# Forgetting attention in a decoder layer: the diagonal's mask as a selection on Pool instead of a product on TensorE

**Profiler page.** How to read it: one execution, slowest core, us unless ns; L and a number is a source line. 1 busy time by engine, 2 the same in 40 slices (tenths; PEclk the granted TensorE clock), 3 DMA queues, 4 the chain that set the end, 5 groups by cost and what they waited for, 6 DMA issues and landing times. The chain is left out here.

```text
span 2231.6 us, 33308 instructions
## 1 busy us (share of the span) xinstructions
PE 2068.5 (93%) x10408; PEld 968.5 (43%) x10409; DVE 1284.3 (58%) x1353; ACT 818.4 (37%) x1002; POOL 371.6 (17%) x336
## 2 busy tenths in 40 slices
PE   5999999989979999999997999949999999989997
PEld 2555454434433333333332555524444444444443
DVE  4974434400049889888997466663444444466562
ACT  3552222211135555555554222321333333345341
POOL 1000200000016423442252000011111111111211
PEclk9999999999989999999998999869999999999999
DMA  7331312141162444413430443235555555478763
GB/s 276 101 93 62 90 57 76 54 141 47 52 162 66 103 96 111 110 51 89 97 114 21 151 151 115 95 122 182 170 171 172 174 174 176 130 248 265 251 199 67
DMA packets 135314, 283.48 MB, mean 127 GB/s; under 512 B 12523, under 2 KB 45299, under 8 KB 135094
## 3 DMA queue, kind: packets, MB, share of 16 engines
q1 hardware_dynamic: 116784, 230.13, 32.6%
q0 software_dynamic: 12048, 43.60, 8.5%
q10 hardware_dynamic: 6390, 8.54, 1.1%
HBM read 218.93 MB, written 63.31 MB: 126 GB/s over the span
## 5 line engine op out<-in xcount | busy, mean ns | idle before, releaser
L1036 ACT ACTIVATE prob<-ring 128x1024 f32<-128x1024 f32 (+1 forms) x320 | 272.3, 894 | 197.3 <-PE ring L966 181.1
L1083 DVE TENSOR_TENSOR den<-den,prob 128x1024 f32<-128x1024 f32 (+3 forms) x256 | 324.8, 1269 | 34.2 <-ACT prob L1036 14.7
L980 PE MATMUL ops<-prob,v 128*64 128x512 f32 (+3 forms) x1280 | 272.5, 545 | 11.0 <-ACT prob L1036 8.3
L1726 ACT ACTIVATE act_g<-gps 128x512 f32<-128x512 f32 x40 | 23.9, 597 | 456.6 <-PE gps L1671 456.6
L1671 PE MATMUL gps<-o_hi,x_hi 128*128 x640 | 155.9, 388 | 10.6 <-DVE o_hi L1749 8.0
L1639 POOL DMA_INDIRECT out_dram<-ys,idx_to x39 | 62.6, 1604 | 538.7 <-DVE ys L1781 525.3
L1671 PE MATMUL ups<-o_lo,x_hi 128*128 x640 | 151.2, 379 | 0.0
L980 PEld LDWEIGHTS ops<-prob,v 128*64 128x64 f32 x1280 | 77.3, 136 | 142.9 <-issue 87.9
L465 PE MATMUL acc<-w_hi,u_hi 128*128 128x512 f16 x512 | 124.4, 387 | 0.0
L962 PE MATMUL ring<-t_lo,t_hi 128*128 128x512 f16 (+3 forms) x320 | 112.5, 354 | 10.6 <-PEq L87 10.6
L465 PE MATMUL acc<-w_hi,u_lo 128*128 128x512 f16 x512 | 121.7, 381 | 0.0
(11 more groups left out here) (324 smaller groups left out, 3458.6 us busy)
## 6 DMA issues: line engine op xcount, KB each, us to landing
t_hi<-in_moe_w_gate_dram SPq DMA_DIRECT2D x16, 2048.0 KB, 9.2
t_lo<-in_moe_w_up_dram SPq DMA_DIRECT2D x16, 2048.0 KB, 14.4
down_stage<-in_moe_w_down_dram SPq DMA_DIRECT2D x16, 2048.0 KB, 7.7
ada_rows<-in_ada_w_dram SPq DMA_DIRECT2D x64, 256.0 KB, 2.8
w_stage<-in_fox_w_in_dram SPq DMA_DIRECT2D x12, 1024.0 KB, 9.0
vt<-in_x_dram SPq DMA_DIRECT2D x16, 512.0 KB, 4.7
s_v<-vt ACTq DMA_DIRECT2D x32, 256.0 KB, 2.0
v<-s_v SPq DMA_DIRECT2D x8, 1024.0 KB, 12.2
```

The source lines that it names most:

```text
L980: mm = nc.tensor.matmul(ops[c % 2][rows, w0:CH], v[sl][:, j, rows], prob[i % NPROB][:, a, w0:CH], start=(j == 0), stop=(i == last_of[c]), ...
L1036: nc.scalar.activation(prob[n % NPROB][:, :, w0:CH], ring[r % NRING][:, :, w0:CH], ACT.Exp).then_inc(exp_done, 1)
L1083: nc.vector.tensor_tensor(d, d, pr, ALU.add).then_inc(den_step, 1)
```

**Starting point.**

| | before |
|---|---|
| median of 3 runs | 2233.41 us (2233.15 to 2233.45) |
| the profiled execution's own time | 2233.38 us |
| its span in the profile | 2231.6 us |
| PE busy | 2068.5 us (93%) |
| DVE busy | 1284.3 us (58%) |
| ACT busy | 818.4 us (37%) |
| POOL busy | 371.6 us (17%) |
| mask products (L964), 128 columns | 256, median 217 ns each |
| attention's mask products run from | 630.3 to 1208.1 us |

**Task.**

```python
def masked_softmax(s, mask):
    s = jnp.where(mask, s, NEG_INF)
    m = jnp.max(s, axis=-1, keepdims=True)
    e = jnp.where(mask, jnp.exp(s - m), 0.0)
    den = jnp.maximum(jnp.sum(e, axis=-1, keepdims=True), TINY)
    return e / den, (m + jnp.log(den))[..., 0]
...
    def block(i, qi, ci):
        s = jnp.einsum('bhqd,bhkd->bhqk', qi, k).astype(jnp.float32) * scale
        s = s + ci[..., None] - cum[:, :, None, :]
        qpos = i * Q_BLOCK + jnp.arange(Q_BLOCK)
        p, _ = masked_softmax(s, kpos[None, :] <= qpos[:, None])
        return jnp.einsum('bhqk,bhkd->bhqd', p.astype(v.dtype), v)
```

**Patch.** The product with the mask is taken out of the scores. A diagonal tile's exponential is now followed by `affine_select` on Pool, which writes 0 into the 128 columns of both heads where the key is later than the query. The weighing products and the row sums of such a tile wait for the semaphore `masked` instead of `exp_done`. Pool's row products keep their arithmetic, but are dealt out over the chunks of their own pair (two before the masks of chunk 1, two before those of chunk 2, four before those of chunk 3; in the first pair three and five), and the modulation's place moves from step 25 to step 33 of a pair.

```diff
--- before.py
+++ after.py
@@ -827,6 +827,7 @@
         rows_in, gain_in, wo_in = m.sem("rows_in2"), m.sem("gain_in2"), m.sem("wo_in")
         ada_times, ada_summed, mod_ready, mod_scaled = (m.sem(n) for n in ("ada_times", "ada_summed", "mod_ready2", "mod_scaled2"))
         filled, mod_ps, exp_done, pv_done, den_step = (m.sem(n) for n in ("filled", "mod_ps2", "exp_done", "pv_done", "den_step"))
+        masked = m.sem("masked")
         den_out, o_out, inv_ready, o_ready, oh_ready, ol_ready = (
             m.sem(n) for n in ("den_out", "o_out", "inv_ready", "o_ready", "oh_ready", "ol_ready"))
         av = ada_w[0].rearrange("(k p) n -> p k n", p=P)
@@ -840,7 +841,7 @@
         LAG = 4
         HIGH = LAG + 5
         den_after = {min(last_of[c] + LAG, NS - 1): c for c in range(NC - 1)}
-        mod_after = {pair * PER + (25 if pair else 37): pair for pair in range(PAIRS)}
+        mod_after = {pair * PER + (33 if pair else 37): pair for pair in range(PAIRS)}
 
         items, slot_of = [], {}
         for i in range(0, NS + 2, 2):
@@ -862,6 +863,16 @@
             _, qc, j = steps[i]
             return max(0, j - TPC * qc) * P
 
+        diagonal = [i for i, (_, qc, j) in enumerate(steps) if j >= TPC * qc]
+        mask_of = {i: n for n, i in enumerate(diagonal)}
+
+        def weights_ready(eng, i):
+
+            if i in mask_of:
+                eng.wait_ge(masked, FROM + mask_of[i] + 1)
+            else:
+                eng.wait_ge(exp_done, FROM + i + 1)
+
         def fills(r):
 
             return sum(kind != "mod" for kind, _ in items[:r + 1])
@@ -910,20 +921,35 @@
             @block.gpsimd
             def _(pool):
 
+                def ada_row(pair, k):
+                    n = pair * KT + k
+                    rows = ada[:, n % NAS]
+                    pool.wait_ge(ada_in[n % NAS], FROM + 16 * (n // NAS + 1))
+                    if k == 0:
+
+                        pool.wait_ge(mod_ps, FROM + pair)
+                        nc.gpsimd.tensor_tensor(ada_sum[:, :], rows, cond[:, 0:1].broadcast_to([P, CH]), ALU.mult).then_inc(ada_times, 1)
+                    else:
+                        nc.gpsimd.tensor_tensor(rows, rows, cond[:, k:k + 1].broadcast_to([P, CH]), ALU.mult).then_inc(ada_summed, 1)
+                        pool.wait_ge(ada_summed, FROM + pair * (KT - 1) + k)
+                        pool.wait_ge(ada_times, FROM + n)
+                        nc.gpsimd.tensor_tensor(ada_sum[:, :], ada_sum[:, :], rows, ALU.add).then_inc(ada_times, 1)
+
+                def mask(i):
+                    w0 = left(i)
+                    tile = prob[i % NPROB][:, :, w0:w0 + P]
+                    pool.wait_ge(exp_done, FROM + i + 1)
+                    nc.gpsimd.affine_select(out=tile, in_=tile, compare_op=ALU.is_ge, fill=0.0, base=0,
+                                            pattern=[[0, 2], [1, P]], channel_multiplier=-1).then_inc(masked, 1)
+
                 for pair in range(PAIRS):
-                    for k in range(KT):
-                        n = pair * KT + k
-                        rows = ada[:, n % NAS]
-                        pool.wait_ge(ada_in[n % NAS], FROM + 16 * (n // NAS + 1))
-                        if k == 0:
-
-                            pool.wait_ge(mod_ps, FROM + pair)
-                            nc.gpsimd.tensor_tensor(ada_sum[:, :], rows, cond[:, 0:1].broadcast_to([P, CH]), ALU.mult).then_inc(ada_times, 1)
-                        else:
-                            nc.gpsimd.tensor_tensor(rows, rows, cond[:, k:k + 1].broadcast_to([P, CH]), ALU.mult).then_inc(ada_summed, 1)
-                            pool.wait_ge(ada_summed, FROM + pair * (KT - 1) + k)
-                            pool.wait_ge(ada_times, FROM + n)
-                            nc.gpsimd.tensor_tensor(ada_sum[:, :], ada_sum[:, :], rows, ALU.add).then_inc(ada_times, 1)
+                    rows_before = {1: range(0, 2), 2: range(2, 4), 3: range(4, KT)} if pair else {2: range(0, 3), 3: range(3, KT)}
+                    for qc in range(QC):
+                        for k in rows_before.get(qc, ()):
+                            ada_row(pair, k)
+                        for i in diagonal:
+                            if chunk_of[i] == pair * QC + qc:
+                                mask(i)
                 pool.wait_ge(gain_in, FROM + 16)
                 nc.gpsimd.tensor_scalar(gain2, gain2, float(D) ** 0.5, None, ALU.mult).then_inc(mod_scaled, 1)
                 pool.wait_ge(mod_ready, FROM + PAIRS)
@@ -960,16 +986,13 @@
                     slot_free(r)
                     for a in range(2):
                         nc.tensor.matmul(out[:, a, w0:CH], kA[sl][:, a, ks], qA[sl][:, a, qs], start=True, stop=False)
-                        if j >= TPC * qc:
-                            nc.tensor.matmul(out[:, a, w0:w0 + P], K["mask_rows"][:, :], K["big_ident"][:, :],
-                                             start=False, stop=False, skip_group_check=True)
                         mm = nc.tensor.matmul(out[:, a, w0:CH], kB[sl][0:CK, a, ks], qB[sl][0:CK, a, qs], start=False, stop=True)
                     mm.then_inc(filled, 1)
 
                 def weigh(i):
                     pair, qc, j = steps[i]
                     sl, w0, c = pair % 2, left(i), chunk_of[i]
-                    pe.wait_ge(exp_done, FROM + i + 1)
+                    weights_ready(pe, i)
                     if i % PER == 0:
                         pe.wait_ge(v_in[sl], FROM + 16 * (pair // 2 + 1))
                     if j == 0 and c >= 2:
@@ -1068,7 +1091,7 @@
                 for i, (pair, qc, j) in enumerate(steps):
                     w0, c = left(i), chunk_of[i]
                     d, pr = den[c % 2][:, :, w0:CH], prob[i % NPROB][:, :, w0:CH]
-                    dve.wait_ge(exp_done, FROM + i + 1)
+                    weights_ready(dve, i)
                     if j == 0:
                         if c >= 2:
```

**Forecast.** PE was taken to bound the attention stage, busy for 69.52 of 70.00 us. The sum was 2233.4 - 14 + 4 + 4 = about 2227 us, leaned down to 2226 us, range 2217 to 2241.

**After the run.** New time over old: 1.0051, so slower.

The changed kernel took 2244.48 us (median of 4 runs, 2240.41 to 2249.95) where the kernel before took 2233.43 us. The ratio is 1.0051, with a 95% interval from 1.0029 to 1.0073: slower by half a per cent. The profiled execution took 2240.41 us, the fastest of its four, and its span is 2238.7 us.

What follows compares the result with a forecast made beforehand.

Steps and rivals of the forecast that it cites:

- The products are worth 14 us, "all on PE's path": Attention stage on PE: dropping 256 mask products at 0.055 us each saves 14 us, all on PE's path.
- 8 us of new waits: Attention stage: 4 us of waiting for selections plus about 4 us from DVE slowed by Pool.
- A selection takes 0.5 us: On Pool: a selection over 128 columns took 282 ns, so twice the columns take an estimated 0.5 us.
- Selections slow DVE, 4 us over the stage: 16 more selections per pair on Pool cost DVE 2 to 4 us of slack, about 4 us waiting over the stage.
- Waiting for a selection costs 0.5 us per pair: First chunk of a pair, four narrow tiles with little slack: 0.5 us of new waiting per pair, 4 us in all.
- Dealing the rows out over three chunks "helps there": Pool's row products spread over three chunks instead of one burst help against Pool slowing DVE; no size given.
- late head loads: SP issues head loads behind a row load waiting for Pool; 3 us late in six pairs, DVE slack gone: 2242 us.

**Why the prediction was wrong.**

The prediction was 2226 us with a range up to 2241, from 14 us won on PE and 8 us lost in new waits. The kernel took 2244.5 us against 2233.4 us. Two measures are used below. "PE idle" is the sum of PE's waits from 645 us to the attention stage's last denominators' product; "clock missing" is one minus the granted clock, added up over the same stretch. Both are from one profiled execution of each kernel. A pair of heads is worked on in four chunks of queries.

**The main cause.** PE was not the only limit of the attention stage, and what it was spared came back as waiting for ACT and DVE. PE idle rose from 10.0 to 28.5 us, 18.5 us where the prediction had allowed 8, and the clock missing from 1.7 to 8.5 us, where it had allowed nothing. Less the 14.1 us of mask products this gives 18.5 + 6.8 - 14.1 = 11.2 us of the 13.4 us by which the last denominators' product came later; 2.2 us are not accounted for. PE's waits for ACT grew from 8.3 to 18.0 us, those for the modulation's sum on DVE from 1.2 to 9.2 us. The place that shows how it works is the start of a pair's third chunk. There ACT stands, in program order, at the high part of a finished chunk (the float16 copy of its divided output), which needs DVE's division, and the next exponentials, and with them PE, wait behind it. PE already stood there for 0.49 us per pair before the change, and for 1.77 us after it: 0.43 us because PE now arrives sooner, 0.85 us because the division comes later, DVE's sums ahead of it being longer beside Pool's work.

Three experiments bear on it. With the mask products put back beside the selections the kernel was no slower (2241.8 us). With the high part placed two steps later in the changed kernel, and nothing else altered, the last denominators' product came 14.0 us earlier and the time was 2235.6 us, a ratio of 1.0013 instead of 1.0051; yet PE idle fell only to 24.2 us, since ACT then stood at its next side task behind DVE, and the 8.5 us of missing clock were gone. With Pool's rows and the modulation back at about their old places the time was 2232.2 us and PE idle 19.3 us, though the wait at the high part was then 2.06 us per pair. So that PE's saving turned into waits for ACT and DVE is shown; no single one of these waits is the whole loss. That the waits cause the missing clock is likely, not shown: the three profiles with a regular wait of 1.77 us or more at the high part miss 6.8 to 10.2 us in this stretch, the five others 0 to 1.7 us, one of them with seven waits of about 1.75 us for the modulation.

Point by point:

- *The products are worth 14 us, "all on PE's path".* This step failed. Their price on PE is right (0.055 us each from start to start). But with the products put back beside the selections the kernel took 2241.8 us (ratio 1.0037), no more than without them (2244.5 us, 1.0051), and of the 14.1 us 11.7 us came back as waits. I took PE's 69.52 busy of 70.00 us for the limit. The missing 0.48 us was one wait for ACT at the high part (at 951.13 us), with ACT idle for 2.36 us ahead of it: at that place another chain was already longer than PE's.
- *8 us of new waits.* This term was too small: they were 18.5 us. The term was made of DVE slowed by Pool and of PE waiting for selections; the waits for the modulation and for ACT at the high part were not in it.
- *A selection takes 0.5 us.* Right as the median (497 ns, least 400 ns); the mean is 725 ns. One that began 0.26 us after one of DVE's sums took 1.23 us; one that began just before a sum took 0.41 us, and the sum 1.47 us instead of 1.23.
- *Selections slow DVE, 4 us over the stage.* Wrong as a sum. With the selections on a tile that nobody reads, DVE's wide sums took 1374 ns against 1370 ns without them, and the distance from one pair to the next was the same (72.32 and 72.35 us). What counts is what Pool does at one place: in the changed kernel three entries of DVE ahead of the division took 0.84 us more than before. The Trainium skill, "GPSIMD Engine Reference", section "8. Key points", says that Pool and DVE share their interfaces to the SBUF, with contention for instructions of DVE with two inputs. The trace agrees at that place, with the 0.84 us, and so does the mean of 934 ns of the selections that nobody reads, against 406 ns at least.
- *Waiting for a selection costs 0.5 us per pair.* The number was near, the mechanism was not. Making PE and DVE wait for the selections, with the products kept, added 0.41 us per pair, but PE did not wait for a selection in the narrow tiles of the first chunk, as the prediction had it. DVE waited for Pool (10.4 us for the first tiles of seven pairs and 6.2 us in 16 other waits), its division came later, and PE's wait at the high part grew from 0.91 to 1.33 us.
- *Dealing the rows out over three chunks "helps there".* Wrong. With the rows and the modulation moved and nothing else, the distance from pair to pair grew by 1.38 us. There the 768-wide sum before the division took 1.79 us, beside a row on Pool, instead of 0.95 us (in the change itself 1.15 us, as the selections hold the row back), and PE waited for the modulation's sum on DVE (0.46 us, a new wait). With rows and modulation back at about their old places the changed kernel took 2232.2 us (1.0002): most of the loss goes, and no gain appears.
- *Left out: Pool's tail.* Five operations on the modulation stood behind the last selection, and the next stage started 15.8 instead of 10.7 us after the last denominators' product. Put ahead of the last selections, they let the distance fall to 10.7 us. It shows in the trace; the medians are too coarse for it.
- *Left out: the clock.* Some waits of 1 to 3 us of a PE that had been busy throughout were followed by five microseconds at a granted clock of 0.66 on average. So a wait can cost more than its length.
- *The way to a slower end that I named, late head loads, cost nothing.* They did come later, 25.7 us ahead of the pair that begins at 927.85 us where it had been 68 us, but PE never waited for them. At the closest, the last of a pair's loads landed 0.9 us before the pair began. The time that I gave for it, 2242 us, was near by luck, by another way.

The profiled execution of the change ends only 7.1 us later than that of the kernel before, although its attention stage ends 18.5 us later. The expert stage, with unchanged code, took 704.5 us there instead of 715.5 us, and 8.8 us of the 11.0 are clock (10.4 us missing instead of 19.2). Open is why the same code loses more of it in one execution than in another.

**What to carry to other kernels.**

Before work is taken from the busiest engine, find the next constraint in each part of the loop, and look at the order of the programs of the engines that feed it: an in-order engine that stands at a side task (here ACT's high part behind DVE's division) holds back the main work, and each step that another engine saves there only lengthens the wait. Moving that one task may only bring the next one to the fore. A wait in brackets that is already above zero says that the saving in that loop will not arrive in full. When per-tile work moves onto an engine with a task at the stage's end, that task now stands behind the last tile: put it ahead.

**What the runs showed of the hardware.**

- The clock fell where PE, long at full clock, had stood for only 1 to 3 us, and not each time. The wait of 1.77 us before 804.40 us in the changed kernel was followed by 1.00, and the same wait before 954.41 us by 0.66 over 955 to 960 us. The place in the program does not decide it. Nor does a loss always arrive in full: the pair that follows 804.40 us, with a loss behind its wait of 1.70 us, took 75.00 us instead of 73.36, but the one that follows 954.41 us took 72.55 us with a loss too, for with PE slower its later waits of 0.89 and 1.70 us shrank to none and 0.38 us.
- The expert stage's time followed the missing clock: in eight profiles it took 704.5 to 715.5 us with 10.3 to 19.2 us of clock missing, and 693.9 to 696.3 us without it.
- A selection over 128x256 float32 on Pool took 0.41 us at least and up to 1.49 us beside DVE's sums (the kernel whose selections nobody reads), while adding 112 of them left DVE's wide sums at 1374 against 1370 ns. Where the two met in the changed kernel, the one that had begun first kept its time: a selection begun at 870.94 us, during a sum begun at 870.68 us, took 1.23 us and the sum 1.23 us; one begun at 869.09 us took 0.41 us, and the sum begun at 869.11 us 1.47 us.
